# Input projection of a hybrid decoder layer: k-outer over the arriving x, weights by halves, PSUM by chunk over six banks

## The edit

The projection stage is written anew. Its unit of work is one column chunk of one tile, in one of six PSUM banks by turns. The first five units (the whole of one tile and two chunks of the next) are computed slice of x by slice of x, each slice as it lands; squares are summed on VectorE and GpSimd, and three matmuls with ones end the sum. All x loads and the first weights go to one queue in the order of use, other constants behind them. The following units go by halves of a weight tile, and casts of weights come by halves too. The tiles have a new order, plain key and value tiles first. The preparation of a pair is nine steps of at most two helper matmuls, and each step follows half a unit. Square roots with reciprocals become Ln and Exp on ScalarE, here, in the finish of the delta rule and in the dense stage; ScalarE's table loads are written by hand.

```diff
+EXPLN, SIGM = "natural_log_exp_and_others", "sigmoid_and_others"
...
+def table(g, name):
+    if g.table != name:
+        g.nc.scalar.preload_act_table_set(name)
+        g.table = name
...
+ORDER = [13, 14, 15, 16, 11, 12, 9, 3, 6, 0, 4, 7, 1, 5, 8, 2, 22, 10, 25, 17, 21, 18, 24, 19, 20, 23]
+UNITS = [(n, c0, m) for n, t in enumerate(ORDER) for c0, m in chunks_of(t)]
+LANDED = 5
+FINAL = {n: max(v for v, u in enumerate(UNITS) if u[0] == n) for n in range(len(ORDER))}
+HALF_AT = [(0, 0), (1, 0), (0, 1), (1, 1)] + [(n, h) for n in range(2, len(ORDER)) for h in range(2)]
+HALF_NO = {nh: m for m, nh in enumerate(HALF_AT)}
+WIDE = 256
+STEPS = [(v, h) for v in range(LANDED, len(UNITS)) for h in range(2) if h or UNITS[v][2] > WIDE]
+STEP_OF = {vh: i for i, vh in enumerate(STEPS)}
...
+MIXES = [t for t in ORDER if t < B_Q]
+MIX_AT = {t: first_step(FINAL[ORDER.index(t)] + 1) + 1 for t in MIXES}
+PREP = 9
+PREP_AT = []
+for _p in range(PAIRS):
+    PREP_AT.append(max(MIX_AT[A_V + _p] + 1, MIX_AT[A_R + _p] - 3, *([PREP_AT[-1] + PREP] if _p else [])))
+NSTEP = max(len(STEPS) + 1, PREP_AT[-1] + PREP)
+made = lambda v, h: v + 1 if v < LANDED else LANDED + 2 * (v - LANDED) + h + 1
+bank_of = lambda v: v % 6
 
 
...
+        ones = g.r[:, 0, 0:P]
+        even, odd, turn_even = g.k[:, 0, 0:T], g.k[:, 1, 0:T], g.k[:, 2, 0:T]
+        turn_odd = lambda k: g.v[:, k // 2 % 2, 0:T]
...
+                eng.dma_start(g.par[:, :], a["par"]).then_inc(s["par"], 16)
+                weights(0)
+                weights(1)
+                stream(0)
+                stream(1)
+                weights(2)
+                weights(3)
+                for k in range(2, KT):
+                    stream(k)
                 eng.dma_start(sh[:, :, :], a["sh"]).then_inc(s["sh"], 16)
-                for n, t in enumerate(order):
...
+                weights(0)
+                weights(1)
+                eng.wait_ge(s_x[0], 16)
+                eng.tensor_tensor(even, xs(0), xs(0), ALU.mult).then_inc(s["even"], 1)
+                weights(2)
+                weights(3)
+                eng.wait_ge(s_x[2], 16)
+                eng.tensor_tensor(turn_even, xs(2), xs(2), ALU.mult).then_inc(s["even"], 1)
+                for k in range(2, KT, 2):
+                    if k == 2:
+                        eng.wait_ge(s["even"], 2)
+                    else:
+                        eng.wait_ge(s["sqa"], k - 1 if k == 4 else k)
+                        eng.wait_ge(s["even"], k // 2 + 1)
...
+                def rates(p, i):
...
                 def prepare(p, k):
                     if k == 0:
                         eng.wait_ge(s["wa"], 16)
                         eng.wait_ge(s["th"], 1)
-                        for i in range(6):
-                            rates(p, i // 3, i % 3)
-                    elif k == 1:
+                    if 0 <= k < 3:
+                        rates(p, 2 * k)
+                        rates(p, 2 * k + 1)
+                    elif k == 4:
+                        eng.wait_ge(s["c"], 16)
                         eng.wait_ge(s["kk"], p + 1)
-                        for c, (c0, n) in enumerate(CH):
-                            b = use(p, 6 + c)
-                            nc.tensor.matmul(g.ps[:, b, 0:n], g.blk, e0[:, c0:c0 + n], start=True, stop=True).then_inc(s["use"], 1)
-                    elif k == 3:
+                        norms(p, 0)
+                        norms(p, 1)
+                    elif k == 5:
+                        norms(p, 2)
                         eng.wait_ge(s["rk"], p + 1)
                         b = use(p, 9)
                         nc.tensor.matmul(g.ps[:, b, 0:W], g.blk, g.bn[:, p, :], start=True, stop=True).then_inc(s["use"], 1)
 
...
+                def squares(c0, n, b):
+                    nc.tensor.matmul(g.ps[:, b, 0:n], ones, odd[:, c0:c0 + n], start=True, stop=True).then_inc(s["sum"], 1)
...
+                for k in range(KT):
+                    if k % HK == 0:
+                        eng.wait_ge(s["wl"], 2 * (k // HK) + 2)
+                    eng.wait_ge(s["xh"], k + 1)
+                    eng.wait_ge(s["xl"], k + 1)
+                    for v in range(LANDED):
+                        n, c0, m = UNITS[v]
+                        mm = product(nc, g.ps[:, v, 0:m], (wh[:, n, k, :], wl[:, n, k, :]), (xh[:, k, c0:c0 + m], xl[:, k, c0:c0 + m]),
+                                     k == 0, k == KT - 1)
+                        if k == KT - 1:
+                            mm.then_inc(s["mm"], 1)
+                for v in range(LANDED, NUNIT):
+                    n, c0, m = UNITS[v]
+                    b = bank_of(v)
+                    for h in range(2):
+                        if v == LANDED and h:
+                            eng.wait_ge(s["one"], 1)
+                            eng.wait_ge(s["odd"], 5)
+                            squares(0, 512, 6)
+                            squares(512, 512, 7)
+                        if h == 0:
+                            before = [u for u in range(v) if bank_of(u) == b]
+                            if before:
+                                eng.wait_ge(s["ev"], before[-1] + 1)
+                            if c0 + m == TP:
+                                eng.wait_ge(s["ls"], 1)
+                        eng.wait_ge(s["wl"], HALF_NO[n, h] + 1)
+                        for k in range(HK * h, HK * h + HK):
+                            mm = product(nc, g.ps[:, b, 0:m], (wh[:, n % 2, k, :], wl[:, n % 2, k, :]), (xh[:, k, c0:c0 + m], xl[:, k, c0:c0 + m]),
+                                         k == 0, k == KT - 1)
+                        mm.then_inc(s["mm"], 1)
+                        if v == LANDED and h:
+                            eng.wait_ge(s["ln"], 1)
+                            squares(SEQ, NQ, 6)
+                        if (v, h) in STEP_OF:
+                            side(STEP_OF[v, h])
...
+                        rate(p, 2 * k)
+                        rate(p, 2 * k + 1)
+                    elif k == 3:
+                        eng.wait_ge(s["mix"], MIXES.index(A_K + p) + 1)
                         nc.scalar.activation(g.at[:, p, 0:T], g.k[:, p, 0:T], ACT.Copy, scale=g.col("rwkv_k_k", p))
-                        nc.scalar.activation(e0, g.k[:, p, 0:T], ACT.Square, scale=g.col("rwkv_k_k", p)).then_inc(s["kk"], 1)
-                        eng.wait_ge(s["om"], 2)
+                        nc.scalar.activation(e0, g.k[:, p, 0:T], ACT.Square, scale=g.col("rwkv_k_k", p))
                         eng.wait_ge(s["lx"], 6 * p + 6)
-                        nc.scalar.activation(e1, g.b[:, p, 0:T], ACT.Identity, scale=g.col("rwkv_k_a", p),
-                                             bias=omk[:, p:p + 1]).then_inc(s["e1"], 1)
-                    elif k == 1:
+                        nc.scalar.activation(cu, g.b[:, p, 0:T], ACT.Identity, scale=g.col("rwkv_k_a", p),
+                                             bias=omk[:, p:p + 1]).then_inc(s["kk"], 1)
+                    elif k == 5:
+                        table(g, EXPLN)
                         eng.wait_ge(s["tk"], 4 * p + 3)
-                        nc.scalar.activation(e0, e0, ACT.Sqrt).then_inc(s["rt"], 1)
-                    elif k == 3:
+                        link(nc.scalar.activation(e0, e0, ACT.Ln))
+                        nc.scalar.activation(e0, e0, ACT.Exp, scale=-0.5).then_inc(s["rt"], 1)
+                    elif k == 6:
                         eng.wait_ge(s["cu"], p + 1)
-                        eng.wait_ge(s["k2"], 2 * p + 1)
-                        nc.scalar.activation(e1, cu, ACT.Exp, scale=-RATE).then_inc(s["ex"], 1)
...
+                for v in range(LANDED, NUNIT):
+                    n = UNITS[v][0]
+                    for h in range(2):
+                        if v == LANDED and h:
+                            eng.wait_ge(s["om"], 3)
+                            for i, (c0, m, b) in enumerate(((0, 512, 6), (512, 512, 7), (SEQ, NQ, 6))):
+                                eng.wait_ge(s["sum"], i + 1)
+                                nc.scalar.activation(g.inv[:, c0:c0 + m], g.ps[:, b, 0:m], ACT.Ln, scale=1.0 / D, bias=eps[:, :]).then_inc(s["ln"], 1)
+                                eng.wait_ge(s["ln"], i + 1)
+                                nc.scalar.activation(g.inv[:, c0:c0 + m], g.inv[:, c0:c0 + m], ACT.Exp, scale=-0.5).then_inc(s["inv"], 1)
+                        if v == FINAL[n] and n + 2 < NTILE and n >= 1:
+                            weights(HALF_NO[n + 2, h])
+                        if (v, h) in STEP_OF:
+                            side(STEP_OF[v, h])
...
+                def evict(v):
+                    n, c0, m = UNITS[v]
+                    t = ORDER[n]
+                    eng.wait_ge(s["mm"], made(v, 1))
+                    for i, top in enumerate((0, 512, SEQ)):
+                        if v < 2 * LANDED and c0 + m > top:
+                            eng.wait_ge(s["inv"], i + 1)
+                    if t == A_LORA and c0 == 0:
```

(138 more changed lines are left out.)

241 lines of the change are left out of this document (127 added, 114 removed).

## The computation

```python
def rmsnorm(x, g):
    xf = x.astype(jnp.float32)
    y = xf * lax.rsqrt(jnp.mean(xf * xf, axis=-1, keepdims=True) + NORM_EPS)
    return (y * g.astype(jnp.float32)).astype(x.dtype)
...
    xn = rmsnorm(x, norm_mix)
    h = xn @ w_in
    shifted = jnp.concatenate([prev_pa, pa[:, :-1]], axis=1)
    pa = pa + rwkv_mu * (shifted - pa)
...
    w_log = -jax.nn.softplus(-(w0.astype(f32) + jnp.tanh(lw) @ w2.astype(f32))) - 0.5
    decay = jnp.exp(-jnp.exp(w_log))
    a = jax.nn.sigmoid(a0.astype(f32) + la @ a2.astype(f32))
    kk = heads(k * k_k.astype(f32))
    kk = kk / jnp.maximum(jnp.sqrt(jnp.sum(kk * kk, axis=-1, keepdims=True)), 1e-12)
    k = heads(k * (1.0 + (a - 1.0) * k_a.astype(f32)))
...
```

## Where the time went without the edit

| what | before |
|---|---|
| median of the timed runs | 924.97 us |
| span of the profiled execution | 930.2 us |
| TensorE matmul busy | 731.0 us, 79% |
| TensorE weight load busy | 658.0 us, 71% |
| VectorE, ScalarE, GpSimd busy | 351.2, 260.3, 152.3 us |
| the three matmul lines of a split product (L180 to L182) | 145.1, 140.7, 140.6 us |
| helper matmuls of the preparation, L426 and L439 | 16.2 us (x36), 9.6 us (x18) |
| granted TensorE clock, 40 slices of 23.3 us, the first 14 | 99999969877796 |

### Its profile

One profiled execution on the slowest core, in us unless ns is written; L12 is line 12 of the kernel. 1 busy time (PEld: TensorE's weight loads), 2 busy tenths in 40 slices (PEclk: granted clock), 3 DMA queues, 4 the chain that ended last, 5 costly groups with the idle time before them and its releaser, 6 DMA issues. The chain is left out here.

```text
span 930.2 us, 18682 instructions; the slowest of 8 cores (886.0 to 930.2 us)
## 1 busy us (share of the span) xinstructions
PE 731.0 (79%) x8113; PEld 658.0 (71%) x8113; DVE 351.2 (38%) x842; ACT 260.3 (28%) x489; POOL 152.3 (16%) x245
## 2 busy tenths in 40 slices
PE   0999998978698311786727749999989859999995
PEld 0799986967588211584313548999989749999995
DVE  0652224637464302413005423444535343455501
ACT  1542234325341412801103123332322111333201
POOL 1332231233430470000000010000000000244300
PEclk9999996987779655965857879999999969999998
DMA  8012111122200571000090062121162227588850
GB/s 256 24 47 64 49 47 46 46 68 68 65 27 1 143 210 46 1 1 1 0 250 32 1 217 96 49 93 60 60 206 71 75 65 289 196 281 277 255 174 25
DMA packets 36058, 92.60 MB, mean 100 GB/s; under 512 B 5044, under 2 KB 12724, under 8 KB 35800
## 3 DMA queue, kind: packets, MB, share of 16 engines
q1 hardware_dynamic: 31512, 78.63, 26.3%
q0 software_dynamic: 2560, 8.39, 3.2%
q10 hardware_dynamic: 1904, 4.38, 1.7%
HBM read 89.84 MB, written 4.28 MB: 101 GB/s over the span
## 5 line engine op out<-in xcount | busy, mean ns | idle before, releaser
L180 PE MATMUL ps<-pj_xl,pj_wh 128*128 128x344 f32 (+7 forms) x432 | 145.1, 336 | 14.4 <-DVE cv L631 6.5
L181 PE MATMUL ps<-pj_xh,pj_wh 128*128 128x344 f32 (+7 forms) x432 | 140.7, 326 | 0.0
L182 PE MATMUL ps<-pj_xh,pj_wl 128*128 128x344 f32 (+7 forms) x432 | 140.6, 326 | 0.0
L180 PEld LDWEIGHTS ps<-pj_xl,pj_wh 128*128 128x128 f32 x432 | 88.0, 204 | 20.3 <-issue 12.9
L174 POOL TENSOR_TENSOR pj_wl<-pj_wt,pj_wh 128x512 fp32r<-128x512 f32 x52 | 70.2, 1373 | 174.8 <-ACT pj_wh L488 174.4
L181 PEld LDWEIGHTS ps<-pj_xh,pj_wh 128*128 128x128 f32 x432 | 87.9, 204 | 1.5 <-issue 0.7
L182 PEld LDWEIGHTS ps<-pj_xh,pj_wl 128*128 128x128 f32 x432 | 87.9, 204 | 0.0
L1851 PE MATMUL ps<-de_n,de_wt 128*128 128x138 f32 x704 | 83.2, 280 | 0.0
L1851 PEld LDWEIGHTS ps<-de_n,de_wt 128*128 128x128 f32 x704 | 83.1, 189 | 0.0
L488 ACT CAST pj_wh<-pj_wt 128x512 fp32r<-128x512 f32 x52 | 29.5, 616 | 107.5 <-PE ps L182 107.5
L1490 PE MATMUL ps<-dl_xg,wo 128*128 128x138 f32 x384 | 58.1, 293 | 0.0
(11 more groups left out here) (329 smaller groups left out, 1240.5 us busy)
## 6 DMA issues: line engine op xcount, KB each, us to landing
de_wt<-in_w_up SPq DMA_DIRECT2D x44, 512.0 KB, 4.9
pj_wt<-in_w_in SPq DMA_DIRECT2D x52, 256.0 KB, 2.9
wo<-in_w_in SPq DMA_DIRECT2D x24, 512.0 KB, 3.4
de_wt<-in_w_down SPq DMA_DIRECT2D x16, 512.0 KB, 4.6
wo<-in_w_out SPq DMA_DIRECT2D x8, 512.0 KB, 4.2
wb<-in_wbr SPq DMA_DIRECT2D x4, 768.0 KB, 10.9
de_wt<-in_w_down SPq DMA_DIRECT2D x8, 384.0 KB, 4.1
out_w<-in_win SPq DMA_DIRECT2D x1, 2040.0 KB, 26.1
```

The source lines that it names most:

```text
L180: nc.tensor.matmul(out, wh, xl, start=start, stop=False)
L181: nc.tensor.matmul(out, wh, xh, start=False, stop=False)
L182: return nc.tensor.matmul(out, wl, xh, start=False, stop=stop)
```

## Forecast, written ahead of the run

The prediction took TensorE to bound the kernel where the change acts. Its terms, 30 us at the start, 29 us in the middle and 3 us from later norms, sum to 62 us: 925 to 863 us, range 843 to 888.

## Measured

Change in run time: -6.1%.

The changed kernel takes 871.49 us (median of 5 runs, 868.78 to 874.5) where the kernel before took 927.63 us in the same runs: a ratio of 0.9394 with a 95% interval of 0.935 to 0.9438, 56.1 us less. Forecast were 863 us, so 62 us less.

A forecast was written before the change was run, and what follows sets the result against it.

The forecast's parts named there:

- the two places that the forecast named: Projection: TensorE's start up to 70 us, 30 us less, and the stretch from 120 to 270 us, 29 us less.
- The start: Projection's beginning: products run while x lands, so the point reached at 70 us comes near 40 us, 30 us less.
- the 120 products: Projection's first products, run while x lands: transfers need about 22 us, with the last slice's conversion they end near 28 us.
- The 178th product: Projection: the point reached at 70 us before, with 178 products run, was to be reached near 40 us.
- The middle: Projection, 120 to 270 us: most TensorE gaps gone and the clock near 1.00, 29 us less.
- a few waits for ScalarE stay: Projection, 120 to 270 us: the reason to expect 29 us from 32 us of idle TensorE time and lowered clock.
- the danger that the forecast named itself: Projection: small steps make TensorE pause, clock 0.5 to 0.76, time 941 us; slower by over 1% had chance 0.02.
- The later norms: Norms after the projection: being smaller, they give 3 us.

## Review

### Why the prediction was right, and where its steps missed

The time fell by 56.1 us where 62 us were forecast. The direction and the size of the whole were right, and most of it came from the two places that the forecast named. The size of the whole is partly luck: the projection gave 40.5 us instead of 59 us, and the other 15.6 us, where 3 were forecast, came in part from a cause that the forecast didn't name and in part has no cause that was found.

**The main cause: TensorE works while x lands.** The first five chunks are computed slice by slice, from 12.7 us on, where the old kernel's first matmul waited until 25.4 us for GpSimd's part of the first weights. When TensorE was made to wait until all of x was split, the projection's last matmul moved from 257.6 to 276.9 us and the kernel took 894.7 instead of 871.5 us. That is the largest single piece, 19 us at the end of the stage. The sums of squares, 24 matmuls before that ran as 48 records, were busy for 17.1 us; with most of them left out of the old kernel, its projection ended 8.7 us earlier.

**The start was mis-sized: 30 us forecast, about 22 us measured.** The forecast said that the 120 products computed during the landing would end near 28 us, since the transfers need 22 us. It took the transfers for the pace. But TensorE couldn't start before the first weights and the first slice had landed, been cast and been split, which was at 12.7 us, and 120 products need 18.8 us of their own at 0.157 us, so 31.5 us was the earliest end. The first ten were some 0.29 us apart, and later TensorE waited 1.9 us for a split and then ran at half clock (0.50) for 3.3 us. The 120 products ended near 37 us (12 products ahead of the norm's first matmul at 38.9 us). The 178th product, which the old kernel started at 70 us, started at about 48 us. The splitting had slowed too: ScalarE casts the high part of x and squares slices, VectorE subtracts for the low part and adds squares, GpSimd does both with squares, and VectorE's split of the last slice took 3.41 us beside a busy GpSimd and ended at 33.8 us. But a run without the squares, whose splitting ended at 25.7 us, gained only 2.8 us at the end of the stage: TensorE's own work, counted from its real start, was most of the time.

**The middle was mis-sized: 29 us forecast, about 18 us measured** (40.5 less 22). The mechanism held: six banks by chunk removed the waits for evictions. With the banks given back by tile again, 24 us of those waits came back and the last matmul came 11.4 us later. The step that failed is "a few waits for ScalarE stay": they grew from 5.8 us to 18.5 us (12.1 us for ScalarE's sigmoid, 6.4 us ahead of the norm's helpers, which started 0.1 us after ScalarE's last operation for them), and the clock was 0.89 to 0.91 instead of near 1.00 from 120 to 270 us. The forecast looked at how many helper matmuls go at once. It didn't follow the in-order queues: VectorE was still in the first head pair's last products when TensorE began the second, an eviction stood behind them, ScalarE's shift behind the eviction, and the sigmoid that frees TensorE's bank behind the shift. To this extent the danger that the forecast named itself, small steps that tie TensorE to the in-order queues, was real. Beginning the preparation of the second and third pair 3 and 5 steps later took that away: the kernel took 860.2 us, its last projection matmul started at 246.7 us, and the clock was 1.00 from 120 to 170 us.

**Not forecast: the table loads of another stage.** The forecast had no term for the table loads that are now written by hand. The kernel before had 34 loads, all automatic, and the new one has 11, all by hand; 16 loads of 1.283 us in the prompt part of attention went. The old kernel with hand-written loads and nothing else took 6 us less (3 to 10), of which 3.4 us came in the projection. In the profiled executions the prompt part of attention took 72.0, 72.4 and 78.1 us with the loads, and 66.8 to 68.9 us in five of six executions without them, on cores 0 to 3, which set the time, and 8 us less on cores 4 to 7. The Trainium skill, "ScalarE: Activation LUTs", section "Table sets: the hidden batching unit", says that one set, `natural_log_exp_and_others`, has both Exp and Ln; the trace agrees, as 11 loads serve the whole new kernel and none lies between the Exp and Ln of attention. Its section "What ACT_TABLE_LOAD costs" gives about 1283 ns for the load, which the trace shows too (mean 1283), and 1380 ns of drain beside it, which the trace does not show: in the old kernel, on core 4, a load of 1.28 us began at 326.70 us, 0.02 us after the Exp before it ended, and the Ln began at 327.99 us, so a load cost 1.3 us there.

**The later norms: 3 us forecast, about 3 us measured.** On cores 0 to 3 the stretch with the finish of the delta rule took 29.1 us instead of 31.3 us, and the time behind the last down-projection matmul, with the last norm, 9.6 us instead of 10.7 us; the matmuls between took the same 125.9 us. That the norms are the reason was not tested alone.

**What stays open.** Single steps don't add up: 19 us for the early start, 11 us for the banks and 9 us for the sums were each measured with the others in place. The profiled attention of cores 0 to 3 was 9.4 us shorter, of which putting the loads back returned 3.3 us; the 78.1 us of the old kernel's profile were the longest of nine profiled executions, and another one with the same attention code took 72.4 us, so most of the rest is chance of one execution. Of the 15.6 us outside the projection, 3 us are in the stretches of the later norms and some 4 us are the loads in attention; the other 8 us or so have no cause that was shown. Why engines pause on cores 0 to 3 alone wasn't tried. The new order in which x and the weights are loaded, which may be much of TensorE's earlier start, the new order of the tiles and the smaller steps of the preparation were not run by themselves.

### What to carry to other kernels

When work is moved into the time in which inputs land, its end is the latest of three: the transfers, the conversions in their in-order queues, and the engine's own work counted from its real first start; here the last of these was the longest. When small steps of several engines follow each other, follow one wait through all queues: a bank that ScalarE must free can depend on an eviction behind a long chain of VectorE two hops away, and moving that chain by a few steps was worth 11 us here. And look through a diff for what acts on the whole program, as the hand-written table loads did: count those instructions in every stage. A total that comes out right doesn't show that its parts did.

### What the runs showed of the hardware that was not expected

- On cores 0 to 3, TensorE, ScalarE and VectorE all stand still for up to 21 us at a time while GpSimd issues the page gather (39 us, some 210 GB/s): the longest such pause was 7 to 21 us on each of these cores in all nine profiled executions, and at most 4.4 us on cores 4 to 7, where the same gather at the same rate lets them work. The changed kernel took 68.7 us against 42.6 us for the same part of the stage. The cause is open.
- A VectorE operation on 128x1032 elements that takes 1.28 us alone took 3.41 us beside a running GpSimd operation of the same size; products of the same size, 1.23 us alone, took 2.19 and 2.32 us beside GpSimd's subtractions for the weights.
- The first ten matmuls after the start were some 0.29 us apart, one 0.43 us, although the granted clock reads 1.00 (2.4 GHz) from 12 to 16 us; from 16 us on they were 0.16 us apart. After TensorE's wait of 1.9 us that ended at 28.25 us it was the other way round: six matmuls 0.16 us apart came first, and then, from 29.3 to 32.6 us, the next were 0.29 us apart at a granted clock of 0.50 (1.2 GHz).
